# Differential attention: key tiles in pairs over a two-bank PSUM region

## The chip, the cores and the metric

The kernel runs on one Trainium2 chip, the same program on its 8 cores, each with one element of the batch (2,048 tokens of 1,024 channels) and without talk between the cores. The metric is device time in microseconds (us) of the slowest core. The profile shows one execution, on the slowest core.

## What is computed

An encoder block: a SwiGLU half step, three gated token mixers on one normalised input (neighbourhood attention, differential attention, attention into 256 memory tokens), an output projection, a second SwiGLU half step and a final norm. The change touches the differential attention alone:

```python
def one_block(args):                                   # DIFF_HEADS = 4, SEQ = 2048, dk = 64, dv = 128
    i, q1b, q2b = args
    alibi = -slopes[:, None, None] * jnp.abs(qpos[:, None] - kpos[None, :])[None]
    p1 = softmax(einsum('bhqd,bhkd->bhqk', q1b, k1) * scale + alibi)
    p2 = softmax(einsum('bhqd,bhkd->bhqk', q2b, k2) * scale + alibi)
    w = p1 - lam * p2
    return einsum('bhqk,bhkd->bhqd', w, v)
...
o_diff = rmsnorm(o_diff, diff_subln[l]) * (1.0 - lam_init)
```

## The kernel before

The program is one list of operations in the order of the code (`P.add`, `P.dma`); each is put on the engine that it names, every engine works through its own in that order, and waits on semaphores are added where an operation reads or overwrites what another engine wrote. Nothing is reordered: where a matmul waits, every later matmul stands behind it.

The stages follow each other with fences between them: first SwiGLU (to about 526 us), norm, memory attention, a merge, neighbourhood attention, a merge, differential attention (about 1105 to 1729 us), a merge, output projection (L909), norm, second SwiGLU (from about 1927 us).

In the differential attention each of four heads does this:

- It loads three weight tiles of `w_in` with `load_win` (GpSimd's queue) into slot `wctr % 2` of `wsl`, and the head's distance bias `alib` (SyncE's queue); both are queued a head ahead of their use.
- It projects q, k (`proj_fm`, L569) and v (L831) from `hT` into `qT`/`QB`, `kT` and `vt`, over PSUM banks 6 and 7.
- It runs 128 units, four blocks of 512 queries (n) by two softmax maps (m) by 16 key tiles (kt). `stage_a` of a unit is: score matmul (L844) into a bank of `poolD` (banks 4, 5, 6), VectorE's addition of the bias window into `spr` (L851), ScalarE's exponential into `Et` (L854). `stage_b` is: the P x V matmul (L861) and the row sum as a matmul with ones (L864), each accumulated over 16 key tiles in a bank of its own (banks 0 to 3 for the two maps).
- `pipeline` writes the units down with a look-ahead of two: stage_a of unit i+2 comes before stage_b of unit i.
- After the last key tile of the second map, `stage_b` goes on with the epilogue of the block: Ln and Exp of the two row sums (L870 to L874) on ScalarE, three VectorE operations (L876, L878, L880), a square (L883), a matmul of ones in f32 over the 128 channels into bank 7 (L885), Ln and Exp of it (L887, L890), and the last multiplication on VectorE (L892). Two passes of L885 show in the profile for each one in the program.

In words, "block" below is one n of one head (32 units and an epilogue), and "round" one turn of the steady loop.

Of the kernel before, what the change touches and what calls it, by code (L numbers as in the profile page):

```python
# [13 lines left out]
NT = 16  # L14
# [7 lines left out]
O_NQ, O_NK, O_NV, O_DQ, O_DK, O_DV, O_MQ = 0, 512, 1024, 1536, 2048, 2560, 3072  # L22
# [271 lines left out]
def build_nc():  # L294
    nc = bass.Bass("TRN2", target_bir_lowering=False)
# [29 lines left out]
    def rv(off, nbytes, dt, pat=None, **kw):  # L325
        assert off % 4 == 0 and nbytes % 4 == 0 and off + nbytes <= RB
        v = R[:, off // 4:(off + nbytes) // 4]
        if dt is not F32:
            v = v.bitcast(dt)
        if pat:  # L330
            v = v.rearrange(pat, **kw)
        return v

    banks = [nc.alloc_psum_tensor("B%d" % i, [128, 512], F32) for i in range(8)]

    def bk(i):
        return banks[i][:, :], ("PS", i)

    def bkb(i):
        return banks[i][:, :].bitcast(BF16), ("PS", i)  # L340

    P = Prog(nc, same_engine_sync=SAME_ENGINE_SYNC)

    for i in range(4):
        P.dma("sp", lambda e, i=i: e.dma_start(
            out=xs[:, 4 * i:4 * i + 4, :],
            in_=x_d[512 * i:512 * (i + 1), :].rearrange("(t p) d -> p t d", p=128)),
            writes=[("xs", t) for t in range(4 * i, 4 * i + 4)], stream="x%d" % i)
# [53 lines left out]
    def ffn(wg_d, wu_d, wd_d, tag):  # L402
# [11 lines left out]
        for gi, grp in enumerate(groups):  # L414
# [66 lines left out]
    Et = [rv(SB + 24704 + i * 1024, 1024, BF16) for i in range(4)]  # L481
    otok = rv(SB + 28800, 1024, F32)
    otokb = [rv(SB + 29824 + i * 256, 256, BF16) for i in range(4)]
    spr = [rv(SB + 30848 + i * 2048, 2048, F32) for i in range(2)]
    XO = SB + 34944
    alib = rv(XO, 15872, F32)
# [15 lines left out]
          reads=["par"], writes=["otok"])  # L502
# [23 lines left out]
    for t in range(2):  # L526
# [3 lines left out]
        pb, pk = bkb(6 + t)  # L530
# [69 lines left out]
    def pipeline(units, stage_a, stage_b, look, with_index=False):  # L600
        nU = len(units)
        for i in range(nU + look):
            if i < nU:
                stage_a(units[i], i) if with_index else stage_a(units[i])
            if i >= look:
                stage_b(units[i - look], i - look) if with_index else stage_b(units[i - look])

    wctr = [0]

    def load_win(cols):  # L610
        s = wctr[0] % 2
        wctr[0] += 1
        for i, c0 in enumerate(cols):
            wload(wsl[s][i], win_d[:, c0:c0 + 128], ("wsl", s, i), "wsl%d" % s)
        return s
# [182 lines left out]
    df_pre = {}  # L798

    def pre_df():  # L800
        df_pre[0] = load_win([O_DQ, O_DK, O_DV])
        P.dma("sp", lambda e: e.dma_start(out=alib, in_=alibi_d[0]), writes=["alib"], stream="alibi")
    merge(1, wbr_d[1], False, after_first=pre_df)
    P.fence()
# [9 lines left out]
    sublnc = stat[:, 37:38]  # L814
    P.add("dve", lambda e: e.tensor_scalar(out=sublnc, in0=par[:, 440:441], scalar1=1.0 - LAM_INIT, scalar2=None,
                                           op0=ALU.mult), reads=["par"], writes=["sublnc"])
    poolD = Rot([bk(4), bk(5), bk(6)])
    for h in range(4):
        if h in df_pre:
            s = df_pre[h]  # L820
        else:
            s = load_win([O_DQ + h * 128, O_DK + h * 128, O_DV + h * 128])
            P.dma("sp", lambda e, h=h: e.dma_start(out=alib, in_=alibi_d[h]), writes=["alib"], stream="alibi")
        proj_fm(qT, 0, wsl[s][0], ("wsl", s, 0), 0.125, split=True)
        proj_fm(kT, 0, wsl[s][1], ("wsl", s, 1), 1.0)
        for g in range(4):
            pb, pk = poolC.next()
            for tt_ in range(4):
                t = 4 * g + tt_
                for k in range(KD):  # L830
                    P.add("pe", lambda e, k=k, t=t, tt_=tt_, pb=pb, s=s: e.matmul(  # L831
                        pb[:, tt_ * 128:(tt_ + 1) * 128], lhsT=hT[:, k, t * 128:(t + 1) * 128],
                        rhs=wsl[s][2][:, k, :], start=(k == 0), stop=(k == KD - 1)),
                        reads=[("wsl", s, 2), ("hT", t)], writes=[pk])
            P.add("dve", lambda e, g=g, pb=pb: e.tensor_copy(
                out=vt[:, 4 * g:4 * g + 4, :], in_=pb.rearrange("p (t c) -> p t c", t=4)),
                writes=[("v", g), pk])
        units = [(n, m, kt) for n in range(4) for m in range(2) for kt in range(NT)]
        OS = {0: (bk(0), bk(1)), 1: (bk(2), bk(3))}

        def stage_a(u, ui):
            n, m, kt = u
            pb, pk = poolD.next()
            P.add("pe", lambda e, m=m, kt=kt, n=n, pb=pb: e.matmul(  # L844
                pb, lhsT=kT[:, kt * 128:(kt + 1) * 128],
                rhs=QAB[m][:, n * 512:(n + 1) * 512], start=True, stop=True),
                reads=[("kT", kt // 4), ("qT", n)], writes=[pk])
            sp_, spk = spr[ui % 2], ("spr", ui % 2)
            E, ek = Et[ui % 4], ("E", ui % 4)
            off = n * 512 - kt * 128 + 1920  # L850
            P.add("dve", lambda e, sp_=sp_, pb=pb, off=off: e.tensor_tensor(  # L851
                out=sp_, in0=pb, in1=alib[:, off:off + 512], op=ALU.add),
                reads=["alib"], writes=[spk, pk])
            P.add("act", lambda e, sp_=sp_, E=E: e.activation(out=E, in_=sp_, func=AF.Exp),  # L854
                  reads=[spk], writes=[ek])

        def stage_b(u, ui, h=h):
            n, m, kt = u
            E, ek = Et[ui % 4], ("E", ui % 4)
            (ob, obk), (sb, sbk) = OS[m]  # L860
            P.add("pe", lambda e, E=E, kt=kt, ob=ob: e.matmul(  # L861
                ob, lhsT=vt[:, kt, :], rhs=E, start=(kt == 0), stop=(kt == NT - 1)),
                reads=[ek, ("v", kt // 4)], writes=[obk])
            P.add("pe", lambda e, E=E, kt=kt, sb=sb: e.matmul(  # L864
                sb, lhsT=onesb, rhs=E, start=(kt == 0), stop=(kt == NT - 1)),
                reads=[ek, "onesb"], writes=[sbk])
            if m == 1 and kt == NT - 1:
                (o1, o1k), (s1, s1k) = OS[0]
                (o2, o2k), (s2, s2k) = OS[1]
                P.add("act", lambda e: e.activation(out=tA, in_=s1, func=AF.Ln), writes=["tA", s1k])  # L870
                P.add("act", lambda e: e.activation(out=tB, in_=s2, func=AF.Ln), writes=["tB", s2k])
                P.add("act", lambda e: e.activation(out=tA, in_=tA, func=AF.Exp, scale=-1.0),
                      reads=["tA"], writes=["tA"])
                P.add("act", lambda e: e.activation(out=tB, in_=tB, func=AF.Exp, scale=-1.0),  # L874
                      reads=["tB"], writes=["tB"])
                P.add("dve", lambda e: e.tensor_tensor(out=tA, in0=o1, in1=tA, op=ALU.mult),  # L876
                      reads=["tA"], writes=["tA", o1k])
                P.add("dve", lambda e: e.tensor_tensor(out=tB, in0=o2, in1=tB, op=ALU.mult),  # L878
                      reads=["tB"], writes=["tB", o2k])
# [12 lines left out]
                P.add("dve", lambda e, n=n, h=h: e.scalar_tensor_tensor(  # L892
                    out=oT[:, h, n * 512:(n + 1) * 512], in0=tA, scalar=sublnc, in1=tB,
                    op0=ALU.mult, op1=ALU.mult),
                    reads=["tA", "tB", "sublnc"], writes=[("oT", h, n)])

        pipeline(units, stage_a, stage_b, 2, with_index=True)
    P.fence()
    merge(2, wbr_d[2], False)
    P.fence()  # L900
# [80 lines left out]
```

How the kernel before makes its waits and increments, by code:

```python
            def run(engname, eng):  # L209
                for op in per_eng[engname]:
                    wl = waits_of[op.idx]
                    attach = None
                    if ATTACH_WAIT and wl and not op.is_dma:
                        attach = wl[-1]
                        wl = wl[:-1]
                    for key, val in wl:
                        sem = st_sem[key[1]] if key[0] == "d" else eng_sem[key[1]]
                        eng.wait_ge(sem, val)
                    ins = op.fn(eng)
                    if attach is not None:
                        key, val = attach
                        sem = st_sem[key[1]] if key[0] == "d" else eng_sem[key[1]]
                        ins._wait_ge(sem, val)
                    if op.is_dma:
                        ins.then_inc(st_sem[op.stream], 16)
                    elif op.signal:
                        ins.then_inc(eng_sem[op.eng], 1)
                if engname == "sp":
                    for s in final_wait_streams:
                        eng.wait_ge(st_sem[s], stream_count[s])
```

## Time and profile before

| what | value |
|---|---|
| median of the runs shown | 2667.15 us (2438.93, 2667.15, 2717.94) |
| the profiled execution | 2439.07 us; span of its slowest core 2437.5 us |
| cores' spans | 2415.2 to 2437.5 us |
| PE busy | 2049.0 us (84%) |
| DVE busy | 990.6 us (41%) |
| ACT busy | 900.1 us (37%) |
| POOL busy | 120.2 us (5%) |

PE is TensorE's matmuls, PEld its weight loads, DVE is VectorE, ACT ScalarE, POOL GpSimd, SP SyncE. "R" in a row is the one large buffer in SBUF from which nearly every tile is cut, "B" a PSUM bank. A row of the timeline is: start in us from the span's start, duration in us (of all, where several follow each other), engine, line, operation, out<-in, shapes, how many; in brackets how long the engine stood idle before it and what released it. A line can be that of a helper, and a few matmul records are missing from the trace.

### The profile page before, as it was taken

To read this page: it belongs to the slowest core of one execution; us is meant where nothing else is said; L and a number is where in the kernel's file an instruction comes from. 1 tells how busy PE (TensorE), PEld (TensorE's weight loads), DVE (VectorE), ACT (ScalarE), POOL (GpSimd) and SP (SyncE) were. 2 spreads that over 40 slices of the span, in tenths; PEclk is the share of its full clock that TensorE was granted. 3 is DMA by queue.
4 is the path that set the end of the run, shared out by engine and by line. 5 is a ranking of instruction groups with operands and counts; after the bars stand their busy time and mean duration, and the time that the engine had idled before them with its cause. 6 is when DMAs were issued, how large, how long until landed. Compare 5 with 4: busy or idle time off the path is not lost.

```text
span 2437.5 us, 27435 instructions; the slowest of 8 cores (2415.2 to 2437.5 us)
## 1 busy us (share of the span) xinstructions
PE 2049.0 (84%) x11256; PEld 949.3 (39%) x11424; DVE 990.6 (41%) x1576; ACT 900.1 (37%) x1526; POOL 120.2 (5%) x140
## 2 busy tenths in 40 slices
PE   1999999985769999697878787787797499999995
PEld 1444444442324677343232232232243244444442
DVE  1332323262222122255747756567452413232327
ACT  5201010162312656325757756667422410101013
POOL 1000000000011010110000000000110000000000
PEclk9999999986779999899989998898898799999998
DMA  9333331004063242432010000000232352222103
GB/s 215 48 35 44 35 35 18 1 1 65 5 62 38 28 47 26 68 31 27 0 43 5 1 34 1 34 1 0 22 31 35 48 79 29 44 35 35 18 1 147
DMA packets 148780, 89.57 MB, mean 37 GB/s; under 512 B 89776, under 2 KB 137008, under 8 KB 148144
## 3 DMA queue, kind: packets, MB, share of 16 engines
q0 software_dynamic: 143104, 61.12, 22.2%
q1 hardware_dynamic: 5552, 26.70, 3.2%
q8 instruction: 89, 1.46, 0.3%
q14 instruction: 35, 0.29, 0.0%
HBM read 140.54 MB, written 8.39 MB: 61 GB/s over the span
## 4 chain that ended last, share of the span: by engine, by line
PE 71%; DVE 12%; ACT 9%; DMA 6%; issue 2%; POOL 0%; DVEq 0%; SPq 0%; POOLq 0%; ACTq 0%
PE B L453 13%; PE B L432 12%; PE B L437 12%; PE B L639 7%; PE B L569 6%; DVE R L851 5%; ACT R L854 5%; PE B L634 4%; PE B L861 3%; PE B L909 2%; DVE hT L395 2%; DMA xs<-x 2%; PE B L864 2%; PE B L844 2%; PE B L885 1%
## 5 line engine op out<-in xcount | busy, mean ns | idle before, releaser
L444 ACT ACTIVATE R<-B 128x512 f32<-128x512 f32 x176 | 105.1, 597 | 777.4 <-PE B L432 777.4
L854 ACT ACTIVATE R<-R 128x512 bf16<-128x512 f32 x512 | 321.9, 630 | 120.8 <-DVE R L851 101.8
L851 DVE TENSOR_TENSOR R<-B,R 128x512 f32<-128x512 f32 x512 | 345.9, 690 | 50.4 <-PE B L844 38.8
L432 PE MATMUL B<-hT,R 128*128 128x512 bf16 x1382 | 331.8, 380 | 27.4 <-DMA R<-ffn_w_up 26.0
L437 PE MATMUL B<-hT,R 128*128 128x512 bf16 x1378 | 330.8, 380 | 1.6
L446 DVE TENSOR_TENSOR R<-B,R 128x512 bf16<-128x512 f32 x176 | 121.6, 691 | 512.5 <-PE B L437 512.5
L453 PE MATMUL B<-R 128*128 128x512 bf16 x1378 | 308.3, 379 | 2.0 <-DVE xs L457 0.4
L861 PE MATMUL B<-R 128*128 128x512 bf16 x504 | 198.4, 394 | 40.7 <-ACT R L854 20.3
L457 DVE SCALAR_TENSOR_TENSOR xs<-B,xs 128x512 f32<-128x512 f32 x256 | 176.9, 691 | 132.5 <-PE B L453 129.6
L432 PEld LDWEIGHTS B<-hT,R 128*128 128x128 bf16 x1408 | 138.0, 98 | 192.4 <-issue 27.5
L437 PEld LDWEIGHTS B<-hT,R 128*128 128x128 bf16 x1408 | 138.0, 98 | 167.3 <-issue 1.9
L453 PEld LDWEIGHTS B<-R 128*128 128x128 bf16 x1408 | 134.5, 98 | 174.4 <-DVE xs L457 22.7
L864 PE MATMUL B<-R 128*128 128x512 bf16 x504 | 193.1, 383 | 2.0 <-ACT R L854 1.4
L844 PE MATMUL B<-R 128*128 128x512 bf16 x496 | 191.6, 388 | 1.3 <-issue 0.9
L639 PE MATMUL B<-hT,R 128*128 128x512 bf16 x754 | 184.2, 385 | 0.7
L569 PE MATMUL B<-hT,R 128*128 128x512 bf16 x623 | 154.7, 410 | 16.5 <-DMA R<-w_in 6.7
L648 ACT ACTIVATE R<-B,par 128x512 f32<-128x512 f32 x96 | 66.0, 687 | 236.0 <-PE B L639 236.0
L861 PEld LDWEIGHTS B<-R 128*128 128x128 bf16 x512 | 50.2, 98 | 250.2 <-ACT R L854 238.5
L634 PE MATMUL B<-R 128*128 128x512 bf16 x374 | 100.2, 388 | 50.6 <-DMA R<-w_in 39.4
L639 PEld LDWEIGHTS B<-hT,R 128*128 128x128 bf16 x768 | 76.2, 99 | 93.9 <-issue 5.7
L569 PEld LDWEIGHTS B<-hT,R 128*128 128x128 bf16 x640 | 66.4, 105 | 105.6 <-issue 30.5
L768 ACT ACTIVATE R<-B 128x512 bf16<-128x512 f32 x224 | 89.6, 458 | 36.4 <-PE B L763 34.1
(111 smaller groups left out, 1711.2 us busy)
## 6 DMA issues: line engine op xcount, KB each, us to landing
R<-ffn_w_gate POOLq DMA_DIRECT2D x22, 512.0 KB, 8.1
R<-ffn_w_up POOLq DMA_DIRECT2D x22, 512.0 KB, 6.6
R<-ffn_w_down POOLq DMA_DIRECT2D x6, 1536.0 KB, 15.4
xs<-x SPq DMA_DIRECT2D x4, 2048.0 KB, 30.9
y<-R SPq DMA_DIRECT2D x16, 512.0 KB, 4.0
R<-alibi SPq DMA_DIRECT2D x4, 1984.0 KB, 8.1
R<-w_in POOLq DMA_DIRECT2D x28, 256.0 KB, 4.8
R<-w_gate POOLq DMA_DIRECT2D x24, 256.0 KB, 4.3
```

Source lines behind the costliest of these rows:

```text
L432: P.add("pe", lambda e, k=k, pg=pg, sl=sl, cc=cc, n=n: e.matmul(pg, lhsT=wgs[sl][:, k, cc * 128:(cc + 1) * 128], rhs=hT[:, k, n * 512:(n + ...
L437: P.add("pe", lambda e, k=k, pu=pu, sl=sl, cc=cc, n=n: e.matmul(pu, lhsT=wus[sl][:, k, cc * 128:(cc + 1) * 128], rhs=hT[:, k, n * 512:(n + ...
L453: P.add("pe", lambda e, c=c, po=po, t=t, j=j, wd=wd, ncg=ncg: e.matmul(po, lhsT=actT[:, c, t * 128:(t + 1) * 128], rhs=wd[:, c, j * 512:(j ...
L457: P.add("dve", lambda e, po=po, t=t, j=j: e.scalar_tensor_tensor(out=xs[:, t, j * 512:(j + 1) * 512], in0=po, scalar=0.5, in1=xs[:, t, j * ...
L569: P.add("pe", lambda e, k=k, n=n, pb=pb: e.matmul(pb, lhsT=slot_ap[:, k, :], rhs=hT[:, k, n * 512:(n + 1) * 512], start=(k == 0), stop=(k ...
L634: P.add("pe", lambda e, k=k, py=py, sl=sl, n=n: e.matmul(py, lhsT=wbrs[sl][:, k, :], rhs=oT[:, k, n * 512:(n + 1) * 512], start=(k == 0), ...
L639: P.add("pe", lambda e, k=k, pg=pg, sl=sl, n=n: e.matmul(pg, lhsT=wgts[sl][:, k, :], rhs=hT[:, k, n * 512:(n + 1) * 512], start=(k == 0), ...
L844: P.add("pe", lambda e, m=m, kt=kt, n=n, pb=pb: e.matmul(pb, lhsT=kT[:, kt * 128:(kt + 1) * 128], rhs=QAB[m][:, n * 512:(n + 1) * 512], st ...
L851: P.add("dve", lambda e, sp_=sp_, pb=pb, off=off: e.tensor_tensor(out=sp_, in0=pb, in1=alib[:, off:off + 512], op=ALU.add), reads=["alib"] ...
L854: P.add("act", lambda e, sp_=sp_, E=E: e.activation(out=E, in_=sp_, func=AF.Exp), reads=[spk], writes=[ek])
L861: P.add("pe", lambda e, E=E, kt=kt, ob=ob: e.matmul(ob, lhsT=vt[:, kt, :], rhs=E, start=(kt == 0), stop=(kt == NT - 1)), reads=[ek, ("v", ...
L864: P.add("pe", lambda e, E=E, kt=kt, sb=sb: e.matmul(sb, lhsT=onesb, rhs=E, start=(kt == 0), stop=(kt == NT - 1)), reads=[ek, "onesb"], wri ...
```

## The change

`stage_a` and `stage_b` now handle two neighbouring key tiles. PSUM banks 4 to 7 become two regions of two banks, `pairs`. The score matmuls of the two tiles go into the two halves (the odd tile first, so that the two bias windows, 128 columns apart, can be read as one overlapping pattern with ascending addresses). One addition over 128 x 1024 and one exponential over 128 x 1024 follow; then four matmuls, P x V and row sum for either half. The look-ahead of `pipeline` goes from 2 to 1. Each of the two `spr2` and two `E2s` buffers holds a pair; the second `spr2` lies where weight slot 1 was, so the heads' weights are forced into slot 0. `bk(7)` of the epilogue is now the second half of the second region.

```diff
-    banks = [nc.alloc_psum_tensor("B%d" % i, [128, 512], F32) for i in range(8)]
+    banks = [nc.alloc_psum_tensor("B%d" % i, [128, 512], F32) for i in range(4)]
+    pairs = [nc.alloc_psum_tensor("PP%d" % i, [128, 1024], F32) for i in range(2)]
...
-    def load_win(cols):
-        s = wctr[0] % 2
+    def load_win(cols, force=None):
+        s = wctr[0] % 2 if force is None else force
...
-            s = load_win([O_DQ + h * 128, O_DK + h * 128, O_DV + h * 128])
+            s = load_win([O_DQ + h * 128, O_DK + h * 128, O_DV + h * 128], force=0)
...
-    poolD = Rot([bk(4), bk(5), bk(6)])
+    spr2 = [rv(SB + 30848, 4096, F32), rv(SB + 18560, 4096, F32)]
+    E2s = [rv(SB + 24704, 2048, BF16), rv(SB + 26752, 2048, BF16)]
...
-        units = [(n, m, kt) for n in range(4) for m in range(2) for kt in range(NT)]
+        units = [(n, m, kp) for n in range(4) for m in range(2) for kp in range(NT // 2)]
...
         def stage_a(u, ui):
-            n, m, kt = u
-            pb, pk = poolD.next()
-            P.add("pe", lambda e, m=m, kt=kt, n=n, pb=pb: e.matmul(
-                pb, lhsT=kT[:, kt * 128:(kt + 1) * 128],
-                rhs=QAB[m][:, n * 512:(n + 1) * 512], start=True, stop=True),
-                reads=[("kT", kt // 4), ("qT", n)], writes=[pk])
...
+            pp = pairs[ui % 2]
+            pka, pkb = ("PS", 4 + 2 * (ui % 2)), ("PS", 5 + 2 * (ui % 2))
+            for half, kt in ((0, kt1), (1, kt0)):
+                P.add("pe", lambda e, m=m, kt=kt, n=n, pp=pp, half=half: e.matmul(
+                    pp[:, half * 512:(half + 1) * 512], lhsT=kT[:, kt * 128:(kt + 1) * 128],
+                    rhs=QAB[m][:, n * 512:(n + 1) * 512], start=True, stop=True),
+                    reads=[("kT", kt // 4), ("qT", n)], writes=[pka if half == 0 else pkb])
+            sp2, spk = spr2[ui % 2], ("spr2", ui % 2)
+            E2, ek = E2s[ui % 2], ("E2", ui % 2)
+            off1 = n * 512 - kt1 * 128 + 1920
+            a0 = alib[:, off1:off1 + 512]
+            awin = bass.AP(a0.tensor, a0.offset, [list(a0.ap[0]), [128, 2], [1, 512]])
+            P.add("dve", lambda e, sp2=sp2, pp=pp, awin=awin: e.tensor_tensor(
+                out=sp2.rearrange("p (h c) -> p h c", h=2), in0=pp[:, :].rearrange("p (h c) -> p h c", h=2),
+                in1=awin, op=ALU.add),
+                reads=["alib"], writes=[spk, pka, pkb])
+            P.add("act", lambda e, sp2=sp2, E2=E2: e.activation(out=E2, in_=sp2, func=AF.Exp),
                   reads=[spk], writes=[ek])
...
+            for half, kt in ((0, kt1), (1, kt0)):
+                Eh = E2[:, half * 512:(half + 1) * 512]
+                first = (kp == 0 and half == 0)
+                last = (kp == NT // 2 - 1 and half == 1)
+                P.add("pe", lambda e, Eh=Eh, kt=kt, ob=ob, first=first, last=last: e.matmul(
+                    ob, lhsT=vt[:, kt, :], rhs=Eh, start=first, stop=last),
+                    reads=[ek, ("v", kt // 4)], writes=[obk])
+                P.add("pe", lambda e, Eh=Eh, sb=sb, first=first, last=last: e.matmul(
+                    sb, lhsT=onesb, rhs=Eh, start=first, stop=last),
+                    reads=[ek, "onesb"], writes=[sbk])
...
-        pipeline(units, stage_a, stage_b, 2, with_index=True)
+        pipeline(units, stage_a, stage_b, 1, with_index=True)
```

Where the instructions stand on TensorE, at the start of a head's units. B0 to B6 are PSUM banks; L844 is the score matmul, L861 P x V, L864 the row sum. Before:

```order
L844 MATMUL B4<-R 128x512
L844 MATMUL B5<-R 128x512
L844 MATMUL B6<-R 128x512
L861 MATMUL B0<-R 128x512
L864 MATMUL B1<-R 128x512
L844 MATMUL B4<-R 128x512
```

After, with PP0 and PP1 the two regions, L854 the score matmul, L879 P x V and L882 the row sum:

```order
L854 MATMUL PP0<-R 128x512 x2
L854 MATMUL PP1<-R 128x512 x2
L879 MATMUL B0<-R 128x512
L882 MATMUL B1<-R 128x512
L879 MATMUL B0<-R 128x512
L882 MATMUL B1<-R 128x512
L854 MATMUL PP0<-R 128x512 x2
```

Three single units stood ahead of the first P x V, and one score matmul followed behind two matmuls; now two pairs stand ahead of it, and the next pair's scores follow behind four.

TensorE again, around the epilogue's matmul of the first block (L885 before, L903 after). Before, it writes bank 7, which no score matmul uses:

```order
L861 MATMUL B2<-R 128x512
L864 MATMUL B3<-R 128x512
L885 MATMUL B7<-R 128x512
L844 MATMUL B5<-R 128x512
L861 MATMUL B0<-R 128x512
L864 MATMUL B1<-R 128x512
L844 MATMUL B6<-R 128x512
```

After:

```order
L879 MATMUL B2<-R 128x512
L882 MATMUL B3<-R 128x512
L903 MATMUL PP1<-R 128x512
L854 MATMUL PP1<-R 128x512 x2
L879 MATMUL B0<-R 128x512
L882 MATMUL B1<-R 128x512
L879 MATMUL B0<-R 128x512
L882 MATMUL B1<-R 128x512
L854 MATMUL PP0<-R 128x512 x2
```

The epilogue's matmul keeps its place ahead of the next scores, and now shares region PP1 with them.

## Rows read from the trace of the kernel before

**Rows 1.** The chain in order of time: start, us, what; the first head's epilogue matmuls.
```profile
1156.30 2.09 PE B L885 x2
1190.28 2.09 PE B L885 x2
1224.15 2.09 PE B L885 x2
1257.08 2.07 PE B L885 x2
```
**Rows 2.** The timeline, columns as told above, at the first head's first additions.
```profile
1124.93 2.07 DVE L851 TENSOR_TENSOR R<-B,R 128x512 f32<-128x512 f32 x3
```
**Rows 3.** The timeline, one round of the steady loop in the first block.
```profile
1136.61 2.08 DVE L851 TENSOR_TENSOR R<-B,R 128x512 f32<-128x512 f32 x3 [0.26 <-PE B L844]
...
1137.33 2.02 ACT L854 ACTIVATE R<-R 128x512 bf16<-128x512 f32 x3 [0.32 <-DVE R L851]
...
1138.02 0.39 PE L861 MATMUL B<-R 128*128 128x512 bf16 x1
...
1138.24 0.38 PE L864 MATMUL B<-R 128*128 128x512 bf16 x1
1138.24 0.10 PEld L844 LDWEIGHTS B<-R 128*128 128x128 bf16 x1
...
1138.94 2.08 DVE L851 TENSOR_TENSOR R<-B,R 128x512 f32<-128x512 f32 x3 [0.26 <-PE B L864]
```
**Rows 4.** The page's costliest groups: busy us, mean ns, idle before.
```profile
L854 ACT ACTIVATE R<-R 128x512 bf16<-128x512 f32 x512 | 321.9, 630 | 120.8 <-DVE R L851 101.8
L851 DVE TENSOR_TENSOR R<-B,R 128x512 f32<-128x512 f32 x512 | 345.9, 690 | 50.4 <-PE B L844 38.8
```
**Rows 5.** The timeline, the epilogue of the first head's first block.
```profile
1150.64 0.69 DVE L851 TENSOR_TENSOR R<-B,R 128x512 f32<-128x512 f32 x1 [0.25 <-PE B L844]
...
1152.37 0.59 ACT L871 ACTIVATE R<-B 128x512 f32<-128x512 f32 x1
...
1156.30 2.07 PE L885 MATMUL B<-R 128*128 128x512 f32 x2 [5.33 <-ACT R L883]
...
1158.41 0.69 ACT L887 ACTIVATE R<-B,epsb 128x512 f32<-128x512 f32 x1 [2.17 <-PE B L885]
...
1159.02 0.63 PE L864 MATMUL B<-R 128*128 128x512 bf16 x1
...
1159.45 0.63 PE L844 MATMUL B<-R 128*128 128x512 bf16 x1
...
1159.79 0.75 DVE L892 SCALAR_TENSOR_TENSOR R<-R,stat 128x512 bf16<-128x512 f32 x1 [4.21 <-ACT R L890]
...
1160.46 2.07 DVE L851 TENSOR_TENSOR R<-B,R 128x512 f32<-128x512 f32 x3
```
**Rows 6.** Groups by line and shape: busy us, mean ns, idle; lengths 1,024 and 512.
```profile
L395 DVE TENSOR_TENSOR hT<-B,par 128x1024 bf16<-128x1024 bf16 x48 | 56.0, 1218 | 58.9 <-PE B L392 58.6
...
L377 ACT ACTIVATE R<-xs 128x1024 bf16<-128x1024 f32 x48 | 50.7, 1056 | 96.4 <-DVE xs L913 57.2 <-DMA xs<-x 27.0 <-DVE xs L457 11.8
...
L883 ACT ACTIVATE R<-R 128x512 f32<-128x512 f32 x16 | 10.1, 629 | 26.0 <-DVE R L880 26.0
```
**Rows 7.** Stretches: length, busy us (count) PE PEld DVE ACT POOL, granted clock, DMA.
```profile
664.00:668.00 4.00, 2.38 (x16) 0.97 (x13) 1.79 (x8) 2.23 (x5) 0.00 (x0) 1.00 0.00 0
668.00:672.00 4.00, 2.76 (x14) 1.42 (x15) 1.79 (x8) 1.51 (x3) 0.00 (x0) 0.56 0.01 4
1124.00:1128.00 4.00, 2.55 (x16) 0.96 (x14) 3.33 (x6) 1.88 (x4) 0.87 (x1) 1.00 0.29 30
1128.00:1132.00 4.00, 3.74 (x17) 1.10 (x16) 3.38 (x6) 3.42 (x6) 0.00 (x0) 1.00 0.38 37
...
1160.00:1164.00 4.00, 2.88 (x13) 0.81 (x11) 3.64 (x6) 2.34 (x4) 0.00 (x0) 1.00 0.00 0
1164.00:1168.00 4.00, 3.74 (x17) 1.13 (x17) 3.39 (x6) 3.29 (x6) 0.00 (x0) 1.00 0.00 0
```

More of the change, by code:

```diff
@@ L332, in rv, with bank_ap @@
         return v
-    banks = [nc.alloc_psum_tensor("B%d" % i, [128, 512], F32) for i in range(8)]
+    banks = [nc.alloc_psum_tensor("B%d" % i, [128, 512], F32) for i in range(4)]
+    pairs = [nc.alloc_psum_tensor("PP%d" % i, [128, 1024], F32) for i in range(2)]
+    def bank_ap(i):
+        if i < 4:
+            return banks[i][:, :]
+        return pairs[(i - 4) // 2][:, ((i - 4) % 2) * 512:((i - 4) % 2 + 1) * 512]
     def bk(i):
-        return banks[i][:, :], ("PS", i)
+        return bank_ap(i), ("PS", i)
     def bkb(i):
-        return banks[i][:, :].bitcast(BF16), ("PS", i)
+        return bank_ap(i).bitcast(BF16), ("PS", i)
     P = Prog(nc, same_engine_sync=SAME_ENGINE_SYNC)
@@ L800, in pre_df @@
     def pre_df():
-        df_pre[0] = load_win([O_DQ, O_DK, O_DV])
+        df_pre[0] = load_win([O_DQ, O_DK, O_DV], force=0)
         P.dma("sp", lambda e: e.dma_start(out=alib, in_=alibi_d[0]), writes=["alib"], stream="alibi")
@@ L837, in build_nc @@
                 writes=[("v", g), pk])
-        units = [(n, m, kt) for n in range(4) for m in range(2) for kt in range(NT)]
+        units = [(n, m, kp) for n in range(4) for m in range(2) for kp in range(NT // 2)]
         OS = {0: (bk(0), bk(1)), 1: (bk(2), bk(3))}
         def stage_a(u, ui):
-            n, m, kt = u
-            pb, pk = poolD.next()
-            P.add("pe", lambda e, m=m, kt=kt, n=n, pb=pb: e.matmul(
-                pb, lhsT=kT[:, kt * 128:(kt + 1) * 128],
-                rhs=QAB[m][:, n * 512:(n + 1) * 512], start=True, stop=True),
-                reads=[("kT", kt // 4), ("qT", n)], writes=[pk])
[L848 to L854, printed above, removed]
+            n, m, kp = u
+            kt0, kt1 = 2 * kp, 2 * kp + 1
+            pp = pairs[ui % 2]
[15 more added lines that the diff above has]
+            P.add("act", lambda e, sp2=sp2, E2=E2: e.activation(out=E2, in_=sp2, func=AF.Exp),
@@ L855, in stage_a @@
                   reads=[spk], writes=[ek])
         def stage_b(u, ui, h=h):
-            n, m, kt = u
-            E, ek = Et[ui % 4], ("E", ui % 4)
+            n, m, kp = u
+            kt0, kt1 = 2 * kp, 2 * kp + 1
+            E2, ek = E2s[ui % 2], ("E2", ui % 2)
             (ob, obk), (sb, sbk) = OS[m]
-            P.add("pe", lambda e, E=E, kt=kt, ob=ob: e.matmul(
-                ob, lhsT=vt[:, kt, :], rhs=E, start=(kt == 0), stop=(kt == NT - 1)),
-                reads=[ek, ("v", kt // 4)], writes=[obk])
@@ L864, in stage_b @@
[L864 to L867, printed above, removed]
+            for half, kt in ((0, kt1), (1, kt0)):
[8 more added lines that the diff above has]
+                    reads=[ek, "onesb"], writes=[sbk])
@@ L868, in stage_b @@
+            if m == 1 and kp == NT // 2 - 1:
                 (o1, o1k), (s1, s1k) = OS[0]
```

## The prediction

> **What bounds the kernel now.** I read the chain of work that ended last, then the timeline of one steady stretch of the differential attention, then the timeline of its epilogue. In the chain the reader should find the two matmuls of L885, which close each block of 32 units: they stand 33.98 and 33.87 us apart inside a head, 32.93 before the head's last one [rows 1], and the first one comes 31.37 us after the head's first add at 1124.93 [rows 2]. Four such blocks make a head, and the other three heads repeat them, so 16 blocks are all that this change can move directly.
>
> A block is a loop and an epilogue. In the steady loop the adds come in threes, 2.33 us from one three to the next (1136.61 to 1138.94) [rows 3]. No engine is full in it: three adds take 3 x 0.69 = 2.07 and three exponentials 1.89 [rows 4]. What fills 2.33 is one round trip: add start to exponential start 0.72; exponential start to the P x V matmul (L861) 0.69; from there over the row-sum matmul (L864) and the next score matmul (L844) to the next add 0.92 [rows 3]. The sum is 2.33. It closes because TensorE works in program order: the score matmul of unit i+3 stands behind the P x V of unit i, which waits for the exponential of unit i. The loop is a latency with three units in it, 0.78 us a unit.
>
> In the epilogue VectorE adds nothing from 1151.33 (1150.64 + 0.69) to 1160.46, since the next add is queued behind L892; 1151.33 to L885 is 4.97 and L885 to the next add 4.16 [rows 5]. Check: 32 adds are ten rounds (23.3) and two more adds (0.70 + 0.69), 24.7; with 9.13 that makes 33.8, against the 33.98 and 33.87 measured.
>
> **The change, part by part.** *Two units become one.* Add and exponential now cover 1,024 columns. VectorE: 512 columns take 0.690; the multiplication from PSUM at L395 has 1,024 columns and takes 1.218; two separate adds would take 1.38 [rows 4, 6]. I take 1.22, by the row of like length and kind. ScalarE: Square and Exp of 512 columns from SBUF take 0.629 and 0.630, Square of 1,024 columns 1.056; two separate ones take 1.26 [rows 4, 6]. I take 1.06, since the 512-column rows agree. So a pair saves 0.16 on VectorE and 0.20 on ScalarE, 41 us of VectorE time over 256 pairs. None of that counts while neither engine is what the loop waits for.
>
> The Trainium skill ("Advanced Engine Details and Errata", TRN2 Errata, The Read-Write Bubble) advises tiles of 512 or 1,024 elements to spread a cost that each VectorE and ScalarE instruction pays; the rows agree that 1,024 columns cost less than twice 512. By that rule alone the time would fall by the 41 us; it counts engine time, while the loop is made of latencies.
>
> *Look-ahead 1 instead of 2.* The score matmuls of pair i+2 now stand behind four P x V and sum matmuls of pair i, which wait for one exponential of the whole pair. Round trip: add 1.22 + 0.03; exponential 1.06 + 0.06 to the first P x V; then 0.92 plus three more matmuls in line at 0.22 each [rows 3], 1.58. Sum 3.95 us, with two pairs, four units, inside it: **0.99 us a unit against 0.78**. TensorE needs 12 x 0.22 = 2.64 of it, VectorE 2.44, ScalarE 2.12: none becomes the bound. The second pair's chain trails the first by the add, 1.22, and 0.10 more, since the first pair's six matmuls (1.32) must pass.
>
> *Epilogue.* Its own instructions are unchanged, but the exponential ahead of L870 is 0.43 longer: 4.97 becomes 5.40. L885 now writes bank 7, which is also the second half of pair region 1; the score matmul for it waits for L887 to read bank 7 until 1159.10 (1158.41 + 0.69). I cost this at nothing, because the add it feeds is queued behind L892 until 1160.46. If that cover were gone, six matmuls at the slower pitch of 0.43 (1159.02 to 1159.45) after 1159.15 would bring the following pair's scores at 1162.5, 0.8 after a back-to-back add; twelve epilogues have a successor, so at most 10 us.
>
> *Weights always in slot 0.* The loads of a head now wait until the projections of the head before have read the slot; they still have a whole attention phase (about 132 us by rows 1 and 2) to land, and their number is the same. The bias tile is loaded as before. Cost nothing.
>
> **Sum.**
> - First block of a head: one more score matmul 0.22, eight rounds 31.6, add 1.22, to L885 5.40: 38.44. Before 31.37: +7.1.
> - Two middle blocks: 4.16 + 1.32 + seven rounds 27.65 + 1.22 + 5.40 = 39.75. Before 33.92: +5.8 each.
> - Last block, where no pair runs ahead and L871 must wait for the last sums: 4.16 + 27.65 + 1.22, exponential 1.09, 0.06, three matmuls 0.66, 0.49 from the last to its reader (0.92 less two of 0.22), and 3.93 from L871 to L885 [rows 5]: 39.26. The same working for before (nine rounds 20.97, two add pitches 1.39, 0.69, 0.66, 0.06, 0.22, 0.49, with 4.16 and 3.93) gives 32.57: +6.7.
> - A head: 7.1 + 11.7 + 6.7 = 25.5; four heads: 102 us.
>
> The profiled execution took 2439.07 us (span 2437.5), so I forecast 2541, 4.2% slower. The median of the runs shown, 2667.15, is 228 us above that execution, while their lowest, 2438.93, is equal to it; sum and forecast are for an execution like the profiled one.
>
> If both 1,024-column instructions cost twice the 512-column ones, a round gains 0.36; 29 rounds a head and one such pair in each of 16 blocks outside the rounds make 42 + 6 = 48 us more, 2589. With the 10 us at the epilogue the upper end of this case is 2599; small errors in the rounds (0.15 each) put its lower end at 2524.
>
> **Rivals.**
>
> *A: the clock falls inside the loop.* TensorE's granted clock in the loop is 1.00 now, its 2.4 GHz level [rows 7]. With 1.32 of matmuls per 1.97 us it gets gaps. For it: in the memory attention a stretch in which TensorE was busy 2.38 of 4 us was followed by one at 0.56, mostly its 1.2 GHz level. Against it: at the head's start it was busy 2.55 of 4 us and after an epilogue 2.88 of 4, both at 1.00, and the next stretches stayed there [rows 7]. Price: at a pitch of 0.43 the round trip is 1.25 + 1.12 + five matmuls 2.15 + 0.74 to the add (0.49 and the 0.25 by which a matmul at that level is longer, 0.63 against 0.38 in rows 5 and 3) = 5.26, which TensorE nearly fills (12 x 0.43), so it should come back as it does after each epilogue. Half the rounds at each level: 29 x 4 x 1.31 / 2 = 76 us more, **2617**. The Trainium skill ("TensorE: Matmul & The Clock Gate", A second HAM failure mode: psum-queue depth-cycling) tells of a kernel that moved through PSUM banks with short idles between matmul groups and fell from the higher level again and again; no run shown here has this loop, so it gets a chance of its own.
>
> *B: engine time is what counts.* If the adds could follow each other regardless of the round trip, the 41 us of VectorE time would be gained: **2398**, within 2%. Against it: VectorE stands 0.26 idle in each round now and is released by TensorE's matmul [rows 3].
>
> *C (faster): TensorE doesn't hold the next scores behind the waiting P x V.* It decides if a score matmul of pair i+2 starts before the exponential of pair i has ended. Then adds run back to back: a middle block is 4.16 + 16 x 1.22 + 5.40 = 29.1, 4.8 less than now, 16 blocks 77 us, **2362**. Against it: the score matmul in rows 3 loads right behind L864, never ahead of a waiting L861.
>
> **How the numbers follow.** The forecast 0.82, A 0.10, B 0.05, C 0.03. The likeliest case spans 2524 to 2599; its middle nine tenths lie from 2524 to about 2585, and the range goes on to 2620 to hold A as priced: 2520 to 2620. Faster by over 2% (about what a measurement of this kernel can tell from no change) is C, 0.03; within 2% is B and a loop some 50 us cheaper than worked out, 0.07; slower is the rest, 0.90.
>
> **What would show it.** Right: adds of about 1.22 and exponentials of about 1.06; two adds, then a gap, about 3.95 us from one such group to the next; VectorE and ScalarE busy less than now and idle more; L885 some 39.7 us apart; first P x V of a pair waiting for the exponential, clock 1.00 in the loop. Wrong: adds back to back (B, C), a granted clock near 0.50 between epilogues (A), or 1,024-column instructions far from 1.22 and 1.06.

## The result and the profile after

The changed kernel is slower: 1.0386 times the kernel before, 95% interval 1.0372 to 1.0399. Its profiled execution took 2534.28 us, against 2439.07 before: 95.2 us more, where 102 had been worked out. The medians read otherwise, 2522.35 us of ten runs before and 2533.32 of nine after, because five of the ten (2600.64 to 2717.94) and one of the nine (2629.25, granted clock 0.89 on four cores against 0.93 on the others) are runs with cores at a lower clock, which the ratio and all times below leave out.

The chain in order of time, the first head's epilogue matmuls (L903, which was L885), answers [rows 1]:

```profile
1161.86 2.09 PE PP L903 x2
1201.09 2.09 PE PP L903 x2
1240.92 2.09 PE PP L903 x2
1279.60 2.08 PE PP L903 x2
...
1822.70 2.09 PE PP L903 x2
```

The last one of the kernel before, in the same view:

```profile
1728.11 2.09 PE B L885 x2
```

The first four stand 39.23, 39.83 and 38.68 us apart instead of 33.98, 33.87 and 32.93. From the head's first add, at 1124.2 by the next view, to its last L903 is 155.4 us, where it was 132.15 [rows 1, 2]: 23.25 more. From that add to the last head's last L903 is 698.5 us, where it was 603.2 (1124.93 to 1728.11): 95.3 more, all of the difference, so it lies where the change was made.

All additions of the changed kernel (line, engine, count, shortest/median/longest in ns, first and last start), then its costliest groups as in [rows 4]:

```profile
L863 DVE TENSOR_TENSOR R<-PP,R x256: 1211/1225/1226, 1124.2 to 1815.3; 128x1024 f32<-128x1024 f32 x128
```
```profile
L863 DVE TENSOR_TENSOR R<-PP,R 128x1024 f32<-128x1024 f32 x256 | 312.3, 1223 | 169.7 <-PE PP L854 164.0
...
L867 ACT ACTIVATE R<-R 128x1024 bf16<-128x1024 f32 x256 | 270.7, 1057 | 264.4 <-DVE R L863 263.6
...
L879 PE MATMUL B<-R 128*128 128x512 bf16 x512 | 199.9, 390 | 142.7 <-ACT R L867 142.7
```

The reader sees an engine-time success and a loss of time side by side: the additions take 312.3 us of VectorE instead of 345.9, the exponentials 270.7 of ScalarE instead of 321.9, and the idle time ahead of them went from 50.4 to 169.7 and from 120.8 to 264.4. VectorE waits for the score matmul (L854), the P x V matmul (L879) for the exponential, the exponential for the addition: a circle of three latencies. One turn of it in the timeline, answering [rows 3]:

```profile
1131.96 2.52 DVE L863 TENSOR_TENSOR R<-PP,R 128x1024 f32<-128x1024 f32 x2 [1.36 <-PE PP L854]
...
1133.22 1.06 ACT L867 ACTIVATE R<-R 128x1024 bf16<-128x1024 f32 x1 [1.53 <-DVE R L863]
1134.33 0.39 PE L879 MATMUL B<-R 128*128 128x512 bf16 x1 [1.11 <-ACT R L867]
...
1135.20 0.59 PE L854 MATMUL PP<-R 128*128 128x512 bf16 x2
...
1135.84 2.52 DVE L863 TENSOR_TENSOR R<-PP,R 128x1024 f32<-128x1024 f32 x2 [1.36 <-PE PP L854]
```

Two adds, 1.36 us of nothing, two adds: 1131.96 to 1135.84 is 3.88 us for two pairs, 0.97 a unit, in place of 0.78. Its parts are 1.26 to the exponential, 1.11 to the first P x V, 1.51 from there to the next add. The clock in this loop (stretches, columns as in [rows 7]):

```profile
1132.00:1136.00 4.00, 2.89 (x14) 1.08 (x13) 2.57 (x3) 2.12 (x2) 0.00 (x0) 1.00 0.00 0
1136.00:1140.00 4.00, 2.88 (x15) 1.05 (x13) 2.57 (x3) 2.12 (x2) 0.00 (x0) 1.00 0.02 4
```

### The profile page after: what moved, and what is told of

Read it like the earlier page. It is cut to its first block, busy times and chain, and to the rows that moved or that the text cites. A ratio compares the mean times of both kernels' runs of the same rounds, so it can differ in the third digit from the quotient of the medians.

```text
span 2532.7 us, 26612 instructions; the slowest of 8 cores (2516.5 to 2532.7 us)
## 1 busy us (share of the span) xinstructions
PE 2051.5 (81%) x11424; PEld 968.4 (38%) x11424; DVE 957.4 (38%) x1320; ACT 850.0 (34%) x1270; POOL 120.3 (5%) x140
## 4 chain that ended last, share of the span: by engine, by line
PE 70%; DVE 13%; ACT 9%; DMA 6%; issue 1%; POOL 0%; SPq 0%; POOLq 0%; DVEq 0%; ACTq 0%
PE PP L459 12%; PE B L438 12%; PE B L443 12%; DVE R L863 6%; PE PP L575 6%; ACT R L867 6%; PE PP L645 4%; PE B L640 3%; PE B L879 3%; PE PP L854 2%; PE B L882 2%; PE PP L927 2%; DVE hT L401 2%; PE B L645 2%; DMA xs<-x 2%; PE PP L903 1%
## 5 line engine op out<-in xcount | busy, mean ns | idle before, releaser
L863 DVE TENSOR_TENSOR R<-PP,R 128x1024 f32<-128x1024 f32 x256 | 312.3, 1223 | 169.7 <-PE PP L854 164.0
L867 ACT ACTIVATE R<-R 128x1024 bf16<-128x1024 f32 x256 | 270.7, 1057 | 264.4 <-DVE R L863 263.6
L438 PE MATMUL B<-hT,R 128*128 128x512 bf16 x1408 | 334.6, 381 | 25.1 <-DMA R<-ffn_w_up 25.1
L443 PE MATMUL B<-hT,R 128*128 128x512 bf16 x1408 | 333.2, 379 | 0.0
L879 PE MATMUL B<-R 128*128 128x512 bf16 x512 | 199.9, 390 | 142.7 <-ACT R L867 142.7
L459 PE MATMUL PP<-R 128*128 128x512 bf16 x1408 | 310.2, 379 | 0.0
L463 DVE SCALAR_TENSOR_TENSOR xs<-PP,xs 128x512 f32<-128x512 f32 x256 | 177.0, 691 | 132.5 <-PE PP L459 129.6
L438 PEld LDWEIGHTS B<-hT,R 128*128 128x128 bf16 x1408 | 138.1, 98 | 192.2 <-issue 27.5
L443 PEld LDWEIGHTS B<-hT,R 128*128 128x128 bf16 x1408 | 137.9, 98 | 166.9 <-issue 1.3
L459 PEld LDWEIGHTS PP<-R 128*128 128x128 bf16 x1408 | 134.5, 98 | 174.4 <-DVE xs L463 22.7
L882 PE MATMUL B<-R 128*128 128x512 bf16 x512 | 197.1, 385 | 0.0
L575 PE MATMUL PP<-hT,R 128*128 128x512 bf16 x640 | 157.1, 410 | 14.0 <-DMA R<-w_in 5.6
L854 PE MATMUL PP<-R 128*128 128x512 bf16 x512 | 161.8, 394 | 4.8 <-ACT R L905 4.2
L879 PEld LDWEIGHTS B<-R 128*128 128x128 bf16 x512 | 50.2, 98 | 278.3 <-ACT R L867 246.2
L640 PE MATMUL B<-R 128*128 128x512 bf16 x384 | 101.9, 389 | 53.2 <-DMA R<-w_in 40.1
L645 PE MATMUL PP<-hT,R 128*128 128x512 bf16 x512 | 124.4, 387 | 0.0
L903 PE MATMUL PP<-R 128*128 128x512 f32 x32 | 33.2, 1141 | 77.6 <-ACT R L901 77.6
```

The costliest lines, as they stand in the source:

```text
L438: P.add("pe", lambda e, k=k, pg=pg, sl=sl, cc=cc, n=n: e.matmul(pg, lhsT=wgs[sl][:, k, cc * 128:(cc + 1) * 128], rhs=hT[:, k, n * 512:(n + ...
L443: P.add("pe", lambda e, k=k, pu=pu, sl=sl, cc=cc, n=n: e.matmul(pu, lhsT=wus[sl][:, k, cc * 128:(cc + 1) * 128], rhs=hT[:, k, n * 512:(n + ...
L459: P.add("pe", lambda e, c=c, po=po, t=t, j=j, wd=wd, ncg=ncg: e.matmul(po, lhsT=actT[:, c, t * 128:(t + 1) * 128], rhs=wd[:, c, j * 512:(j ...
L463: P.add("dve", lambda e, po=po, t=t, j=j: e.scalar_tensor_tensor(out=xs[:, t, j * 512:(j + 1) * 512], in0=po, scalar=0.5, in1=xs[:, t, j * ...
L575: P.add("pe", lambda e, k=k, n=n, pb=pb: e.matmul(pb, lhsT=slot_ap[:, k, :], rhs=hT[:, k, n * 512:(n + 1) * 512], start=(k == 0), stop=(k ...
L640: P.add("pe", lambda e, k=k, py=py, sl=sl, n=n: e.matmul(py, lhsT=wbrs[sl][:, k, :], rhs=oT[:, k, n * 512:(n + 1) * 512], start=(k == 0), ...
```

## The experiments

Theory L: the pace is a round trip through three engines that each work in order, divided by what is in flight. Its rivals are that the wide instructions or the two-bank region themselves cost (W), that engine time counts (E), that a pair leaves too little in flight whatever the order (S), that the weights in one slot come late (Q), and the clock (A). "Kernel before" and "changed kernel" are the two that the document compares.

### The dose of look-ahead, without pairs

```diff
-        pipeline(units, stage_a, stage_b, 2, with_index=True)      # kernel before
+        pipeline(units, stage_a, stage_b, 1, with_index=True)      # b_look1
+        pipeline(units, stage_a, stage_b, 3, with_index=True)      # b_look3
```

> The kernel before, single units, with look-ahead 1 instead of 2: the same round trip of 2.33 us with two units in it instead of three. Theory L: 1.165 us a unit, a block 36.3 + 9.1 = 45.5 instead of 33.9, 16 blocks 185 us more: about 2624, at a granted clock of 1.00 in the loop. Rival A (the clock falls once TensorE has gaps): a round trip of about 3.2 and more, above 2750. Rival E (engine time): 2439.

> The kernel before, single units, with look-ahead 3 instead of 2. Theory L: the next score matmul no longer stands behind a P x V that waits, so VectorE's 0.695 a unit becomes the bound instead of 0.777; a block falls by 32 x 0.08 = 2.6 us, 16 blocks 42 us: about 2397. Rival E (engine time counts, not the round trip): no instruction changes, so 2439.

Measured: look-ahead 1 gave 2619.38 us (one run, so without an interval; 2624 expected). Look-ahead 3 gave 0.9838 of before (0.9803 to 0.9874), runs from 2390.7 to 2400.5 (2397 expected). No instruction differs between the three kernels but for the order on the engines, so E can't say why they differ by over 200 us. The timelines: look-ahead 1, and a stretch of it with its clock; then look-ahead 3, where six adds follow each other without a gap, 4.07 us for six.

```profile
1136.24 1.34 DVE L851 TENSOR_TENSOR R<-B,R 128x512 f32<-128x512 f32 x2 [0.93 <-PE B L844]
...
1138.51 1.34 DVE L851 TENSOR_TENSOR R<-B,R 128x512 f32<-128x512 f32 x2 [0.93 <-PE B L844]
```
```profile
1136.00:1140.00 4.00, 2.40 (x11) 0.73 (x11) 2.68 (x4) 2.01 (x4) 0.00 (x0) 1.00 0.00 0
```
```profile
1134.94 4.07 DVE L851 TENSOR_TENSOR R<-B,R 128x512 f32<-128x512 f32 x6
```

The same round trip, 2.27 us (1136.24 to 1138.51) against 2.33, holds two units with look-ahead 1 and three with look-ahead 2; with 3 it no longer shows.

### The same in the changed kernel: order of the score matmuls

The first two runs carried a fault of mine that is worth showing. The scores of pair i+2 were moved ahead of the P x V of pair i, all of it or its second half, with still two buffers for exponentials:

```diff
-        pipeline(units, stage_a, stage_b, 1, with_index=True)
+        pipeline(units, stage_a, stage_b, 2, with_index=True)      # a_look2
...
+                if half == 0 and not end_of_block:                 # a_mid: in stage_b, after the first half
+                    mid()                                          #   = stage_a of pair i+2
```

> The changed kernel with the look-ahead of the pairs put back from 1 to 2: the score matmuls of pair i+2 stand ahead of the P x V of pair i. Theory L (the round trip through an in-order TensorE sets the pace; pairing by itself is harmless): adds follow each other almost back to back, bound by six matmuls a pair, 6 x 0.216 = 1.29 us; a middle block falls from 39.2 to about 30 (4.16 + 16 x 1.29 + 5.4), some 9 us in each of 16 blocks, less up to 1 us a block for the slower clock after an epilogue: 2385 to 2410 us, faster than the kernel before. Rival W (what costs is in the wide instructions: reading two PSUM banks at once, one exponential over 1,024 columns): within 15 us of the changed kernel's 2534.

> The changed kernel with the same instructions and the same two pairs in flight, but the score matmuls of pair i+2 written between the two halves of pair i's P x V and sum matmuls (at the end of a block behind the epilogue, as now). Theory L: two matmuls fewer stand between the exponential and the next add, 0.43 us a round, 116 rounds: 50 us less, about 2484. Rivals W and E: no instruction changes, 2534.

Measured: 1.3399 (1.3366 to 1.3431) and 1.3297 (1.3252 to 1.3342) of before, some 3264 and 3238 us. With two buffers the exponential of pair i+2 overwrites what pair i still needs, so here P x V of pair i (in a_mid its second half) reads pair i+2's probabilities, which isn't the reference's computation; and being written later in the program, it waits for them. The timeline of a_look2 has a single pair under way, 5.15 us from add to add (1141.40 to 1146.55), and the clock at its 1.2 GHz level:

```profile
1141.40 1.23 DVE L863 TENSOR_TENSOR R<-PP,R 128x1024 f32<-128x1024 f32 x1 [3.92 <-PE PP L854]
...
1146.55 1.22 DVE L863 TENSOR_TENSOR R<-PP,R 128x1024 f32<-128x1024 f32 x1 [3.92 <-PE PP L854]
```
```profile
1140.00:1144.00 4.00, 1.59 (x5) 0.30 (x4) 1.23 (x1) 1.06 (x1) 0.00 (x0) 0.50 0.00 0
```

The runs say nothing of W against L, but they price a loop with one pair in flight. Mended with a third buffer:

```diff
-    E2s = [rv(SB + 24704, 2048, BF16), rv(SB + 26752, 2048, BF16)]
+    E2s = [rv(SB + 24704, 2048, BF16), rv(SB + 26752, 2048, BF16), rv(SB + 22656, 2048, BF16)]
...
-            E2, ek = E2s[ui % 2], ("E2", ui % 2)
+            E2, ek = E2s[ui % 3], ("E2", ui % 3)
```

> The changed kernel with look-ahead 2 and a third buffer for the exponentials (in the room that weight slot 1 leaves free), so that the exponential of pair i+2 doesn't overwrite what the P x V of pair i still has to read. Theory L: the run with two buffers was serial because of that overwrite alone; with three, adds follow each other, bound by six matmuls a pair (1.29 us), a middle block about 30: 2385 to 2410 us at a granted clock of 1.00 in the loop. Rival W (the wide instructions are what costs): 2534, within 15. Rival S (a pair leaves too little in flight whatever the order): between 2450 and 3264.

> The same kernel as the run with look-ahead 2 and three buffers, for an interval. Theory L: 2386, within 5 us. Rival W: 2534.

> The changed kernel with the score matmuls of pair i+2 between the two halves of pair i's P x V, and the third buffer of exponentials. Theory L: two matmuls fewer in the round trip, 0.43 us a round of 3.88, 116 rounds: 50 us less than 2534, about 2484. Rivals W and E: 2534. If the clock falls as in the run with two buffers, above 2600.

Measured: look-ahead 2 with three buffers (a_look2e3) gave 2385.58 and 2387.34, and in the second set 0.9783 of before (0.9763 to 0.9802), runs from 2383.1 to 2389.9. The interleaved order (a_mide3) gave 1.0173 (1.0155 to 1.0191), 2479.9 to 2484.9 (2484 expected). In the timelines, five adds of 1,024 columns follow each other in 6.47 us (look-ahead 2); in the interleaved order the turn is 3.45 us, 0.43 less than 3.88:

```profile
1135.00 6.47 DVE L863 TENSOR_TENSOR R<-PP,R 128x1024 f32<-128x1024 f32 x5
```
```profile
1136.45 2.52 DVE L863 TENSOR_TENSOR R<-PP,R 128x1024 f32<-128x1024 f32 x2 [0.93 <-PE PP L854]
...
1139.90 2.52 DVE L863 TENSOR_TENSOR R<-PP,R 128x1024 f32<-128x1024 f32 x2 [0.92 <-PE PP L854]
```

This decides between L and W: pairs, wide instructions and the two-bank region are all kept, and 148 us go away with the order and the third buffer that it needs. (The third buffer by itself wasn't run; with look-ahead 1 the scores of pair i+2, and so its exponential, come behind the P x V of pair i anyway, so it should change nothing there.) S falls too. Two matmuls moved out of the round trip are worth two matmuls of time.

### What either wide instruction costs in the round trip

```diff
-            P.add("act", ... e.activation(out=E2, in_=sp2, func=AF.Exp), reads=[spk], writes=[ek])
+            for half in range(2):                                  # a_exp512
+                P.add("act", ... out=E2[:, half * 512:(half + 1) * 512], in_=sp2[:, half * 512:...], func=AF.Exp),
+                    reads=[spk], writes=[(ek, half)])
...
+            for half, kt in ((0, kt1), (1, kt0)):                  # a_add512, in place of the wide add
+                P.add("dve", ... in0=pp[:, half * 512:(half + 1) * 512], in1=alib[:, off:off + 512], op=ALU.add),
+                    reads=["alib"], writes=[(spk, half), pka if half == 0 else pkb])
```

> The changed kernel with the exponential of a pair cut into two of 512 columns, each releasing its own P x V. Theory L: the first P x V starts 0.43 us earlier and the second half's exponential ends 0.09 after that half's turn on TensorE, so a round of 3.88 falls by about 0.34; 116 rounds give 39 us: about 2495, although ScalarE is busy some 50 us more. Rival E (engine time, fewer and wider instructions are cheaper): 2534 or up to 50 us more.

> The changed kernel with the addition of a pair cut into two of 512 columns, one exponential as now. Theory L: the first half's add can start one matmul (0.22) earlier and two adds take 1.39 instead of 1.23, so a round changes by -0.06 or, if the first add can't start earlier, by +0.16: 2527 to 2553. Rival E (fewer instructions are what a pair is worth): 41 us of VectorE time more shows in full, 2575.

Measured: two exponentials gave 2484.82 and 2485.07 us, 50 less than the changed kernel (39 expected). Two adds gave 1.0312 of before (1.029 to 1.0334), 2513.8 to 2518.7: some 18 us less (from 7 less to 19 more expected). So splitting either wide instruction again makes the changed kernel faster; E, which asked for up to 50 us more, falls. What splitting them does in the order with look-ahead 2 was not run. One turn of each (first two exponentials, then two adds):

```profile
1137.16 2.52 DVE L863 TENSOR_TENSOR R<-PP,R 128x1024 f32<-128x1024 f32 x2 [1.02 <-PE PP L854]
...
1140.70 2.52 DVE L863 TENSOR_TENSOR R<-PP,R 128x1024 f32<-128x1024 f32 x2 [1.02 <-PE PP L854]
```
```profile
1138.03 2.58 DVE L862 TENSOR_TENSOR R<-PP,R 128x512 f32<-128x512 f32 x4 [1.14 <-PE PP L854]
...
1141.75 2.58 DVE L862 TENSOR_TENSOR R<-PP,R 128x512 f32<-128x512 f32 x4 [1.14 <-PE PP L854]
```

The turns are 3.54 and 3.72 us. The first is as worked out (0.34 less). In the second I missed that two adds in a row start 0.61 apart (1138.03 and 1138.64) and not 0.695, so the exponential starts 1.32 after the first add, against 1.26 with a wide one, while the first add starts a matmul (0.22) earlier. Over 116 rounds the turns give 39 and 19 us; the remaining 11 of the first run, outside the steady rounds, I did not take apart.

### The parts that were costed at nothing

```diff
-                qb, qk = bk(7)
+                qb, qk = bk(3)                                     # a_bank3, on the changed kernel
...
-    def load_win(cols):                                            # b_slot0, on the kernel before
-        s = wctr[0] % 2
+    def load_win(cols, force=None):
+        s = wctr[0] % 2 if force is None else force                # called with force=0 for the four heads
```

> The changed kernel with the epilogue's matmul into bank 3 (whose row sum has been read by then) instead of bank 7, the second half of pair region 1. Theory L: the second score matmul after the epilogue no longer waits for L905 (0.35 us of TensorE idle); it was covered by L910 in most epilogues, and showed in the one of each head after which the clock came back late (1.89 us between the first two adds instead of 1.22): 0 to 8 us less, 2526 to 2534. Rival: the shared bank costs at every epilogue, 12 x 0.7 to 1 us and more with the clock: 2515 or less.

> The kernel before with the one part alone that loads all heads' weights into slot 0. Theory L: the loads still end a whole attention phase ahead of their use: 2439, within 5 us. Rival Q (the weights come late at each head): three heads later by up to the 22 us of a projection each, 2450 to 2505.

Measured: the single weight slot gave 1.0004 of before (0.9993 to 1.0014): it costs nothing, and Q falls. The epilogue's matmul in bank 3 gave 1.04 (1.0378 to 1.0421), runs from 2533.2 to 2541.5: no gain, and within the noise no difference from 1.0386. The wait did go away, but in seven of the twelve blocks that follow an epilogue something took its place. The timeline after one such epilogue of a_bank3 (its two score matmuls now follow each other, 1.06 us for both), and the stretches around it:

```profile
1340.26 1.06 PE L854 MATMUL PP<-R 128*128 128x512 bf16 x2
...
1341.11 0.45 PE L879 MATMUL B<-R 128*128 128x512 bf16 x1
...
1342.05 0.59 PE L854 MATMUL PP<-R 128*128 128x512 bf16 x2
...
1344.91 0.61 PE L879 MATMUL B<-R 128*128 128x512 bf16 x1 [2.27 <-ACT R L867]
```
```profile
1340.00:1344.00 4.00, 2.64 (x9) 0.85 (x7) 2.12 (x3) 1.51 (x3) 0.00 (x0) 0.84 0.01 2
1344.00:1348.00 4.00, 3.08 (x8) 1.17 (x9) 1.20 (x2) 1.92 (x2) 0.00 (x0) 0.58 0.00 0
```

The clock came back early, six matmuls went by at the 2.4 GHz level, TensorE then waited 2.27 us for the first exponential, and the next matmuls ran at 0.61 to 0.63 us each again. The chain of a_bank3 shows the price, first a block without this second fall, then the block above:

```profile
1158.36 2.09 PE B L903 x2
1197.64 2.09 PE B L903 x2
...
1338.39 2.09 PE B L903 x2
1379.14 2.09 PE B L903 x2
```

They are 39.28 and 40.75 us long. The seven blocks with a second fall are 1.2 to 1.6 us longer than their like without it.

### A version that beats both

Look-ahead 2 with three buffers, and the epilogue's operations written one group at a time between the pairs that follow:

```diff
-            if m == 1 and kp == NT // 2 - 1:       # the whole epilogue here
+            if kp == NT // 2 - 1:
+                tasks.extend(epi0(n) if m == 0 else epi1(n, h))    # 2 groups, 6 groups and a pause
...
+            if tasks and i > 2:                    # in the loop over pairs, between stage_a and stage_b
+                tasks.pop(0)()
```

> Look-ahead 2 and three buffers of exponentials, and the epilogue's operations written one group at a time between the next pairs (first map's part after its own last pair, the rest over seven pairs of the next block; its matmul into bank 3). Theory L: an epilogue is a second latency, about 9.5 us a block in which no add runs; spread out, it costs only engine time, about 2.9 us of VectorE: a middle block falls from 30.5 to about 23.6, twelve of 16 by 7 us and the last of each head by some 2: 2386 less 92, about 2295 us. Rival: each piece waits in an in-order queue and delays the pair behind it as long as the epilogue did: 2386.

Measured: 0.9659 of before (0.9636 to 0.9682), 2354.9 to 2359.3 us: 3.4% faster than the kernel before, but only some 30 us of the 92 that I expected beyond look-ahead 2. The rival has the larger part. In the timeline of one deferred epilogue the f32 matmul (L921) waits for the square, which stands behind an exponential, and then VectorE misses its scores for 1.84 us (TensorE's clock stays at 1.00 from 1160 to 1172, where it falls to 0.50 at every epilogue of the changed kernel):

```profile
1161.21 0.61 ACT L918 ACTIVATE R<-R 128x512 f32<-128x512 f32 x1
...
1161.87 1.12 PE L921 MATMUL B<-R 128*128 128x512 f32 x2 [1.00 <-ACT R L918]
...
1164.40 2.52 DVE L863 TENSOR_TENSOR R<-PP,R 128x1024 f32<-128x1024 f32 x2 [1.84 <-PE PP L854]
```

## Why the prediction was wrong, and what of it was right

- **The step that failed is the base of the sum.** The 2541 is 2439.07, one execution, plus 102, "for an execution like the profiled one", set beside a shown median of 2667.15. The 228 us between the two got no term, no rival and no chance, and no reason was given why other runs should be like the lowest of three. What the runs showed: five of ten runs of the kernel before lie 162 to 279 us above that base, one of nine of the changed kernel lies 92 above the highest of the other eight, and the medians differ by 0.4%. Read against 2667.15, the same 2541 is 4.7% faster, while the text says 4.2% slower, and the measured ratio would make 2770 us of it, far above the range of 2520 to 2620. That the median after, 2533.32, lies inside the range is luck as far as the prediction goes: eight of the nine runs were like the profiled one, where five of ten were before. Why runs of one and the same program fall so far apart stays open. The statement that holds is the ratio, 1.0386 measured against 2541 / 2439.07 = 1.042, and the prediction should have given its forecast as that.
- **The cause held, and against the profiled execution the direction and size too.** The step that decided, look-ahead 1 puts the next scores behind four matmuls that wait for one exponential, is what the profile shows, and the runs with the same instructions in another order confirm it: 2386 with look-ahead 2, 2482 interleaved, 2534 as changed. Rival C (TensorE goes round the wait) and rival B (engine time counts) fall: VectorE time fell by 33.6 us (345.9 to 312.3) while the kernel lost 95. The Trainium skill ("Advanced Engine Details and Errata", TRN2 Errata, The Read-Write Bubble) advises large tiles because of a bubble between instructions, and on the cost of one instruction the trace agrees: 1,223 and 1,057 ns for 1,024 columns, less than two of 690 and 630. In the round trip the width was a loss of 0.16 and 0.34 us a turn, as the two splitting runs show.
- **The term of the 102 that was mis-sized is the round**, 3.95 against 3.88. Of its parts 1.25 and 1.12 were measured as 1.26 and 1.11; the last, P x V to next add, was 1.51 and not 1.58. I had rounded a matmul's turn up to 0.22 and carried over 0.49 from the last score matmul to the add; in the changed kernel that is about 0.43 (first of the two at 1135.20, the second 0.21 later, add at 1135.84), and 0.42 with single units and look-ahead 1, so pairing isn't the reason. Why it is shorter was not settled. 116 rounds by 0.07 make 8 us, most of the 9 by which the first head four times over (93.0) falls short of 102; the other heads grew by 0.7 to 1.0 us more each.
- **Block by block:** the first of a head was +6.3 (7.1 said), the middle ones +5.3 and +6.0 (5.8 each), the last +5.8 (6.7).
- **The wide instructions** were taken at 1.22 and 1.06, the lower of two bounds: 1.223 and 1.057. The 48 us kept for the upper ones weren't needed. The 41 us of VectorE time came out as 33.6, because 512 additions had kept VectorE busy for 345.9 us before and not for 512 x 0.69 = 353.
- **The cover over the shared bank was nearly whole.** After the first epilogue of a head the second score matmul waits for L905, yet the two adds after L910 are back to back; after the second the clock is late (the next two score matmuls take 1.06 us and not 0.59) and the second add starts 1.89 us after the first:

```profile
1164.71 0.61 PE L854 MATMUL PP<-R 128*128 128x512 bf16 x1 [0.35 <-ACT R L905]
...
1165.36 0.75 DVE L910 SCALAR_TENSOR_TENSOR R<-R,stat 128x512 bf16<-128x512 f32 x1 [4.21 <-ACT R L908]
...
1166.03 2.42 DVE L863 TENSOR_TENSOR R<-PP,R 128x1024 f32<-128x1024 f32 x2
```
```profile
1205.26 1.22 DVE L863 TENSOR_TENSOR R<-PP,R 128x1024 f32<-128x1024 f32 x1
...
1206.05 1.06 PE L854 MATMUL PP<-R 128*128 128x512 bf16 x2
...
1207.15 1.23 DVE L863 TENSOR_TENSOR R<-PP,R 128x1024 f32<-128x1024 f32 x1 [0.68 <-PE PP L854]
```

  That is the 0.6 by which the second middle block is longer (39.83 against 39.23), 2.4 us in four heads, where I had put nothing, at most 10. With the matmul in bank 3, the same block is 39.21 where the clock doesn't fall a second time.
- **Rival A, the clock in the loop, did not come true**: 1.00 in the changed kernel's loop, and 1.00 even with look-ahead 1 and single units, where TensorE was busy 2.40 of 4 us. The mechanism that the Trainium skill ("TensorE: Matmul & The Clock Gate", A second HAM failure mode: psum-queue depth-cycling) describes, short idles between matmul groups that bring the clock down again and again, was not met in these steady rounds. Right behind an epilogue the clock did fall a second time, in seven blocks of a_bank3 and five of the run with look-ahead 1; a clock of 0.50 that lasted in the loop showed only in the two runs with one pair under way.

## What to carry to other kernels

Before two instructions are made one, work out the round trip from an instruction back to the next use of its buffer, count how many units are in flight in it, and see whether an engine or the trip sets the pace: wide instructions lengthen a trip, and a look-ahead given in wide units must still put the producer of the next unit ahead of the first instruction that waits. A buffer that is filled ahead and read by the last stage needs a copy for every step of look-ahead and one more: the exponentials needed three for look-ahead 2, while two score regions and two `spr2`, which are read again before `stage_a` ends, were enough; with one copy too few it took a third longer than the kernel before, and no longer computed what the reference does. The pair and the order together were worth 2.2% (0.9763 to 0.9802 of before), of which the order had 1.6% without any pair (look-ahead 3, 0.9838): the pair itself brought little.

## What was not expected

- After an epilogue, TensorE's clock can come back and fall again: with the wait on the shared bank removed it rose 3.0 us after the start of L903 in the block shown (1338.39; 3.7 or later in the changed kernel), then TensorE met a 2.27 us wait for the first exponential, and the following matmuls ran at 0.61 to 0.63 us. What the taken wait gained in some blocks was lost in others.
- Additions of 512 columns in a row started 0.63 us apart on average (2.58 for four, the last 0.69 long) in the run with two adds a pair, against 0.695 in the kernel before, whose own rows show 2.08 for three. Why was not settled.
- Spreading the epilogue gave a third of what its idle time promised: in the one epilogue taken apart, links of the chain that wait in in-order queues held up the pairs behind them. VectorE's idle time until a score matmul is 31.2 us over all its additions, against 4.7 in a_look2e3; the rest of the missing 63 us was not taken apart.
